# Hymba-style two-layer decoder step on 8 cores: low parts of layer 1's weights written into their raw slots, splits led by three tiles

## What was changed

Layer 1 keeps only the high parts in slots of their own, eight of them (three that are layer 0's high slots, two own ones, and the three low slots of layer 0). The low part is written over the raw half from which it is computed. So a raw slot comes free when TensorE has used the half, where it came free when the half had been split. The room of two former low slots becomes raw slots 15 and 16, which wait for layer 0's last product. In step m, layer 1 splits tile m + 3 in place of m + 2. The four turns of x into token order, with their copies to `x_tok`, are done two in tile 8 and two in tile 9, in place of one in each of tiles 8 to 11, and the first load over x stands at half 30 in place of 32.

```diff
--- before.py
+++ after.py
@@ -71,12 +71,13 @@
 HK = KT // 2
-RAW1, RAW2, RAW3 = 5, 10, 15
-RAW_FIRST = (0, 1, 2, 3, 4, 5, 6, 7, 0, 1, 2, 3, 8, 9, 4, 5, 6, 7, 0, 1, 2, 3, 8, 9, 4, 7, 0, 1, 2, 3, 8, 9)
-RAW_TURN = (10, 11, 12, 13, 14, 4, 7, 0, 1, 2, 3, 8, 9)
-HS = (3, 5)
-
-LEAD = (1, 2)
+RAW1, RAW2, RAW3, RAW4 = 5, 10, 15, 17
+RAW_FIRST = (0, 1, 2, 3, 4, 5, 6, 7, 15, 16, 0, 1, 2, 3, 8, 9, 4, 5, 6, 7, 15, 16, 0, 1, 2, 3, 8, 9, 4, 7)
+RAW_TURN = (10, 11, 12, 13, 14, 15, 16, 0, 1, 2, 3, 8, 9, 4, 7)
+HS = (3, 8)
+OWN_HI = 5
+
+LEAD = (1, 3)
 NZ = 4
@@ -157,6 +158,8 @@
 WHERE, SHARER = {}, {}
 _last = {}
 for _i, _at in enumerate(SPLITS):
+    if _at == (DEPTH - 1, Q0, 0):
+        _last.update({OWN_HI + _j: _last[_j] for _j in range(HS[0])})
     _slot = (_i if _at[0] == 0 else 2 * (_at[1] - Q0) + _at[2]) % HS[_at[0]]
     WHERE[_at], SHARER[_at] = _slot, _last.get(_slot)
@@ -200,7 +203,7 @@
     else:
         at(VS0 + 2, 4, ("rt", 0))
         for q in range(4):
-            at(Q0 + q, 8, ("xt", q))
+            at(Q0 + q // 2, 8 * (q % 2), ("xt", q))
     return plan
@@ -243,7 +246,7 @@
 def side_bank(l, kind, i):
-    return {"sc": 0, "sd": 1, "vt": i, "tp": 2, "ss": (2 + i, i)[l], "spt": 2, "spv": 3, "pm": (i + 1 - l) % 2, "sg": i % 2}.get(kind, 3)
+    return {"sc": 0, "sd": 1, "vt": i, "xt": i % 2, "tp": 2, "ss": (2 + i, i)[l], "spt": 2, "spv": 3, "pm": (i + 1 - l) % 2, "sg": i % 2}.get(kind, 3)
 PLANS = [side_plan(l) for l in range(DEPTH)]
@@ -270,9 +273,13 @@
             return ctx.enter_context(nc.semaphore(name))
-        x = sb("x", [P, KT, NCOL])
-        mix = sb("mix", [P, KT, NFMAX])
-        w = [sb(f"w{j}", [P, HK, P])[:, :, :] for j in range(RAW1)]
+        with ExitStack() as raw:
+
+            x = raw.enter_context(nc.sbuf_tensor("x", [P, KT, NCOL], F32))
+            mix = raw.enter_context(nc.sbuf_tensor("mix", [P, KT, NFMAX], F32))
+            w = [raw.enter_context(nc.sbuf_tensor(f"w{j}", [P, HK, P], F32)) for j in range(RAW1)]
+        x_low, mix_low = sb("x_low", [P, KT, NCOL], F32R), sb("mix_low", [P, KT, NFMAX], F32R)
+        w_low = [sb(f"w_low{j}", [P, HK, P], F32R)[:, :, :] for j in range(RAW1)]
         w_hi, w_lo = ([sb(f"{n}{j}", [P, HK, P], F32R) for j in range(HS[0])] for n in ("w_hi", "w_lo"))
         with ExitStack() as first:
@@ -284,9 +291,12 @@
         x_tok = h[0:NF[1], :, :].rearrange("p t n -> p (t n)")[:, 0:D]
         g_tok = sb("g_tok", [P, 2 * KT * (XB_LEAD + NF[1])])[0:NF[1], 0:D]
-        for parts, n in ((w_hi, "w_hi"), (w_lo, "w_lo")):
-            parts += [sb(f"{n}{j}", [P, HK, P], F32R) for j in range(HS[0], HS[1])]
-        sb("layer1_rest", [P, 2 * KT * NCOL - KT * NFMAX - 2 * KT * (XB_LEAD + NF[1]) - 2 * (HS[1] - HS[0]) * HK * P])
+        w_hi += [sb(f"w_hi{j}", [P, HK, P], F32R) for j in range(HS[0], OWN_HI)]
+        with ExitStack() as raw:
+
+            w_rest = [raw.enter_context(nc.sbuf_tensor(f"w{j}", [P, HK, P], F32)) for j in range(RAW3, RAW4)]
+        w_rest_low = [sb(f"w_low{j}", [P, HK, P], F32R)[:, :, :] for j in range(RAW3, RAW4)]
+        sb("layer1_rest", [P, 2 * KT * NCOL - KT * NFMAX - 2 * KT * (XB_LEAD + NF[1]) - 2 * (OWN_HI - HS[0]) * HK * P])
         cos, sin, rms, acc = (sb(n, [P, NCOL]) for n in ("cos", "sin", "rms", "acc"))
         turn_t = sb("turn", [P, 2, NCOL])
...
...
...
@@ -488,6 +504,10 @@
             else:
                 eng.wait_ge(z_ready, l * NB + n + 1)
+        def low(at):
+
+            return w_low[LANDS[at][0]] if at[0] else w_lo[WHERE[at]]
+
         def low_ready(eng, at):
             eng.wait_ge(w_split, SPLITS.index(at) + 1)
@@ -580,7 +600,7 @@
             def load_half(l, n, hf):
                 slot, _ = LANDS[(l, n, hf)]
                 before = BEFORE[(l, n, hf)]
-                if before in SPLITS:
+                if before in SPLITS and before[0] == 0:
                     low_ready(sp, before)
                 elif before:
@@ -588,6 +608,9 @@
                 elif RAW2 - 2 <= slot < RAW2:
                     sp.wait_ge(x_ready, KT)
+                elif slot >= RAW3:
+
+                    sp.wait_ge(z_ready, NB)
                 src = w_units[l, n, :, hf * HK * P:(hf + 1) * HK * P].rearrange("p (t c) -> p t c", c=P)
                 if (l, n, hf) == (0, 0, 0):
                     sp.dma_start(w[slot][:, 0:VS0, :], src[:, 0:VS0, :]).then_inc(w_first, 16)
@@ -669,7 +692,7 @@
                         for q in range(4):
                             b, turn = SIDE[(l, "xt", q)]
                             sp.wait_ge(side_full[b], turn + 1)
-                        low_ready(sp, (l,) + divmod(max(m for m, v in enumerate(RAW_FIRST) if v in (5, 6)), 2))
+                        used(sp, l, *divmod(max(m for m, v in enumerate(RAW_FIRST) if v in (5, 6)), 2))
                     if l == DEPTH - 1 and n == OUT0 + 8:
                         sp.wait_ge(group_done, group(OUT0))
@@ -877,7 +900,7 @@
                             pe.wait_ge(mix_ready, parts_done(l, k))
                         o = group_bank(n)[0:NCOL - c0, :]
-                        w_h, w_l = (v[slot][:, kk * 4:(kk + 1) * 4, :] for v in (w_hi, w_lo))
+                        w_h, w_l = (v[:, kk * 4:(kk + 1) * 4, :] for v in (w_hi[slot], low((l, n, hf))))
                         pe.matmul(o, hi, w_h, start=(k == 0), stop=False)
                         pe.matmul(o, hi, w_l, start=False, stop=False)
                         mm = pe.matmul(o, lo, w_h, start=False, stop=(k == KT - 1))
@@ -1234,10 +1257,10 @@
                         act.wait_ge(pool_in, 16 * NPOOL * (l + 1))
                         side.wait_full("pm", g)
                         side.freed(act.activation(mixes[l][:, 8 + g, 0:nf], side.bank("pm", g)[:, 0:nf], ACT.Copy, scale=pscale[:, g:g + 1]), "pm", g)
-                    q = m - Q0
-                    if l == DEPTH - 1 and 0 <= q < 4:
-                        side.wait_full("xt", q)
-                        side.freed(act.activation(x_tok[:, q * 4 * P:(q + 1) * 4 * P], side.bank("xt", q)[0:nf, :], ACT.Copy), "xt", q)
+                    for q in range(4):
+                        if l == DEPTH - 1 and m == Q0 + q // 2:
+                            side.wait_full("xt", q)
+                            side.freed(act.activation(x_tok[:, q * 4 * P:(q + 1) * 4 * P], side.bank("xt", q)[0:nf, :], ACT.Copy), "xt", q)
                     j = m - 9
                     if 0 <= j < s:
                         side.wait_full("ln", j)
@@ -1300,7 +1323,7 @@
                         dve.wait_ge(hi_first, 1)
                         dve.tensor_tensor(w_lo[0][:, 0:c, :], w[LANDS[at][0]][:, 0:c, :], w_hi[0][:, 0:c, :].bitcast(F32), ALU.subtract).then_inc(lo_first, 1)
                     dve.wait_ge(w_hi_ready, SPLITS.index(at) + 1)
-                    dve.tensor_tensor(w_lo[WHERE[at]][:, c:HK, :], w[LANDS[at][0]][:, c:HK, :], w_hi[WHERE[at]][:, c:HK, :].bitcast(F32), ALU.subtract
+                    dve.tensor_tensor(low(at)[:, c:HK, :], w[LANDS[at][0]][:, c:HK, :], w_hi[WHERE[at]][:, c:HK, :].bitcast(F32), ALU.subtract
                                       ).then_inc(w_split, 1)
             def split_mixer(l, i):
```

More of the change, by code:

```diff
@@ L330, in program @@
         vsz = sb("vsz", [P, 4, VS_LEAD + NFMAX])
-        vn = sb("vn", [P, 4, FEAT])
+        with ExitStack() as raw:
+            vn = raw.enter_context(nc.sbuf_tensor("vn", [P, 4, FEAT], F32))
+        vn_low = sb("vn_low", [P, 4, FEAT], F32R)
         stats, mv, rstd = sb("stats", [P, 4, 6]), sb("mv", [P, 4, 2]), sb("rstd", [P, 4])
@@ L344, in program @@
         sq = sb("sq", [P, 2, NCOL])
[L346 to L352, removed]
+        mix_flat, x_flat = ([t[:, :, :].rearrange("p t n -> p (t n)") for t in pair] for pair in ((mix, mix_low), (x, x_low)))
+        mixes = [mix[:, :, :], mix_flat[0][:, 0:KT * NF[1]].rearrange("p (t n) -> p t n", n=NF[1])]
+        w = [[w[j][:, :, :] for j in range(RAW1)], w_low]
+        for i, (xs, vs) in enumerate(((x, vn), (x_low, vn_low))):
+            w[i] += [xs[:, t:t + HK, 0:P] for t in (0, HK)] + [vs[:, 1:3, :].rearrange("p j (t c) -> p (j t) c", c=P)]
+            w[i] += [mix_flat[i][:, KT * NF[1] + j * HK * P:KT * NF[1] + (j + 1) * HK * P].rearrange("p (t c) -> p t c", c=P) for j in range(2)]
+            w[i] += [x_flat[i][:, j * HK * P:(j + 1) * HK * P].rearrange("p (t c) -> p t c", c=P) for j in range(RAW3 - RAW2)]
+            w[i] += [v[:, :, :] for v in (w_rest, w_rest_low)[i]]
+        w, w_low = w
+        w_hi += w_lo[0:HS[0]]
         sq_flat = sq[:, :, :].rearrange("p e n -> p (e n)")
@@ L364, in program @@
         w_first, hi_first, lo_first = sem("w_first"), sem("hi_first"), sem("lo_first")
-        w_landed = [sem(f"w_landed{j}") for j in range(RAW3)]
+        w_landed = [sem(f"w_landed{j}") for j in range(RAW4)]
         mask_in, tab_in, rot_in, ident_in, g_in, att_in, out_done, y_done = (sem(n) for n in (
```

## The computation

```python
for l in range(DEPTH):                       # DEPTH = 2
    h = rmsnorm(x, norm_pre[l])
    z = h @ w_in[l]                          # 2048 -> 5120 columns
    q, k, v, g_att, xb, g_pool, u, vs, g_sgu = split(z)
    A = sliding_window_attention(rope(q), rope(k), v, sinks)   # window 128, 4 KV heads
    B = causal_pooling(xb) @ pool_w          # windows 2/4/8/16
    C = u * spatial_gate(layernorm(vs))      # chunks of 128
    y = concat(A * silu(g_att), B * silu(g_pool), C * silu(g_sgu)) @ w_out[l]   # 2048 -> 2048
    x = x + rmsnorm(y, norm_post[l])
```

## The kernel as it stood

| what | value |
|---|---|
| median of 3 runs | 558.17 us (557.95 to 569.62) |
| profiled execution, its own time | 553.24 us |
| its span on the slowest core | 551.4 us (cores 544.2 to 551.4) |
| TensorE busy | 523.4 us (95%) |
| VectorE busy, ScalarE busy | 414.9 us (75%), 367.8 us (67%) |
| first and last matmul of layer 1's groups start at | 373.0 us, 542.6 us |
| one half split: high part (ScalarE), low part (VectorE) | 1054 ns, 1220 ns |
| starts of neighbouring 512-column matmuls of a half, six to a half | 0.23 us apart |
| loads: halves into w, into x, into mix, issue to landing | 6.7, 12.8, 11.8 us (medians) |

### Profiler output for the unedited kernel

One profiled execution on the slowest core, in us unless ns is written; L12 is line 12 of the kernel. 1 busy time (PEld: TensorE's weight loads), 2 busy tenths in 40 slices (PEclk: granted clock), 3 DMA queues, 4 the chain that ended last, 5 costly groups with the idle time before them and its releaser, 6 DMA issues.

```text
span 551.4 us, 9173 instructions; the slowest of 8 cores (544.2 to 551.4 us)
## 1 busy us (share of the span) xinstructions
PE 523.4 (95%) x3290; PEld 444.8 (81%) x3290; DVE 414.9 (75%) x783; ACT 367.8 (67%) x684; POOL 0.5 (0%) x8
## 2 busy tenths in 40 slices
PE   6999999999999999999999999999987988998994
PEld 6999999877878899999999999996554555665552
DVE  1888577967998767877666658656899896697885
ACT  3777587776667765666755546467667786687872
POOL 0000000000000000000000000000000000000000
PEclk9999999999999999999999999999989798999998
DMA  8978799876665588798989949899999998899982
GB/s 178 305 236 210 190 213 243 232 208 150 174 177 166 156 187 224 197 248 242 199 248 225 227 122 264 238 244 298 308 306 327 338 289 215 255 274 287 332 271 46
DMA packets 46740, 127.48 MB, mean 231 GB/s; under 512 B 8392, under 2 KB 16088, under 8 KB 46624
## 3 DMA queue, kind: packets, MB, share of 16 engines
q1 hardware_dynamic: 46464, 126.72, 83.6%
q10 hardware_dynamic: 232, 0.18, 0.2%
HBM read 125.63 MB, written 1.77 MB: 231 GB/s over the span
## 4 chain that ended last, share of the span: by engine, by line
PE 67%; DVE 15%; DMA 7%; ACT 6%; issue 4%; DVEq 0%; SPq 0%; ACTq 0%
PE z L902 21%; PE z L907 12%; DMA w<-in_w_units 7%; DVE w_lo L1303 7%; PE z L881 5%; PE z L883 5%; PE z L882 5%; PE z L899 5%; PE z L905 3%; PE z L906 3%; ACT w_hi L1007 2%; PE side L705 1%; ACT zz L1056 1%; DVE zz L1358 1%; PE side L710 1%
## 5 line engine op out<-in xcount | busy, mean ns | idle before, releaser
L1303 DVE TENSOR_TENSOR w_lo<-w,w_hi 128x1024 fp32r<-128x1024 f32 (+1 forms) x151 | 183.4, 1219 | 65.3 <-ACT w_hi L1007 63.3
L907 PE MATMUL z<-hs,w_lo 128*128 128x196 f32 (+3 forms) x768 | 200.8, 261 | 0.0
L902 PE MATMUL z<-hs,w_hi 128*128 128x392 f32 (+1 forms) x640 | 196.6, 371 | 2.3 <-DVE w_lo L1303 2.3
L1007 ACT ACTIVATE w_hi<-w 128x1024 fp32r<-128x1024 f32 (+1 forms) x151 | 158.4, 1051 | 48.1 <-PE z L907 24.7
L907 PEld LDWEIGHTS z<-hs,w_lo 128*128 128x128 f32 x768 | 146.9, 191 | 0.0
L902 PEld LDWEIGHTS z<-hs,w_hi 128*128 128x128 f32 x640 | 120.2, 188 | 8.4 <-issue 6.2
L881 PE MATMUL z<-w_hi,h 128*68 128x512 f32 (+1 forms) x128 | 54.1, 423 | 2.7 <-DVE w_lo L1303 2.7
L882 PE MATMUL z<-w_lo,h 128*68 128x512 f32 (+1 forms) x128 | 52.2, 408 | 0.0
L883 PE MATMUL z<-w_hi,h 128*68 128x512 f32 (+1 forms) x128 | 52.1, 407 | 0.0
L905 PE MATMUL z<-hs,w_hi 128*128 128x324 f32 (+1 forms) x128 | 39.3, 307 | 4.1 <-DVE w_lo L1301 4.1
L1303 DVE TENSOR_TENSOR w_lo<-x,w_hi 128x1024 fp32r<-128x1024 f32 x33 | 39.3, 1220 | 5.0 <-ACT w_hi L1007 4.7
(11 more groups left out here) (202 smaller groups left out, 769.2 us busy)
## 6 DMA issues: line engine op xcount, KB each, us to landing
w<-in_w_units SPq DMA_DIRECT2D x160, 512.0 KB, 6.7
x<-in_w_units SPq DMA_DIRECT2D x36, 512.0 KB, 12.8
mix<-in_w_units SPq DMA_DIRECT2D x18, 512.0 KB, 11.8
vn<-in_w_units SPq DMA_DIRECT2D x9, 512.0 KB, 11.4
x<-in_xt SPq DMA_DIRECT2D x7, 324.0 KB, 12.2
w<-in_w_units SPq DMA_DIRECT2D x2, 256.0 KB, 8.2
poolw<-in_pool_w SPq DMA_DIRECT2D x2, 256.0 KB, 7.2
lnp<-in_ln_g SPq DMA_DIRECT2D x2, 256.0 KB, 8.0
```

Of the source, the lines that this page charges most:

```text
L902: pe.matmul(out, hi, rhs(None), start=(i == 0), stop=False)
L907: return pe.matmul(out, lo, rhs(0), start=False, stop=(i == KT - 1))
L1007: act.activation(w_hi[WHERE[(l, n, hf)]][:, c:HK, :], w[slot][:, c:HK, :], ACT.Copy).then_inc(w_hi_ready, 1)
L1303: dve.tensor_tensor(w_lo[WHERE[at]][:, c:HK, :], w[LANDS[at][0]][:, c:HK, :], w_hi[WHERE[at]][:, c:HK, :].bitcast(F32), ALU.subtract).then ...
```

## Timing with the edit

Slower: a run takes 0.81% more time than it did.

The changed kernel takes 560.06 us (median of 16 runs) against 555.61 us of the kernel before (16 runs): the ratio is 1.0081, with a 95% interval of 1.0062 to 1.0101. It is slower by 0.8%, or 4.5 us. Medians here are of all executions; ratios, with their intervals, leave out those in which the cores of one die ran slower and at a lower clock.

A forecast was written before the change was run, and what follows sets the result against it. TensorE and the loads were taken as nearly even in layer 1's groups; half of 6 us of waits and 3 us of clock won, 1 to 2 us given back: 3 us less than 558.2, so 555 us, 548 to 561.

The forecast's parts named there:

- The term that was mis-sized: Layer 1's loads: about nine halves, 13 us, left for a landing of 12 to 13 us; 1 to 2 us given back.
- TensorE has six split halves in hand: Layer 1's groups: TensorE has six split halves ready when ScalarE's waits for loads grow; side work behind such splits comes late.
- The gains: Layer 1's groups: about 6 us of TensorE waits and 3 us of clock can be won, half of it realistically.
- ScalarE's waiting for a used slot: Eight high slots and a lead of three tiles remove most of ScalarE's 21.1 us of waiting for used slots.
- The two more raw slots: Slots 15 and 16 let two more halves load before layer 1's groups, where the DMA share is 0.88.
- The turns of x: The turns of x end two tiles sooner, which takes the 5.1 us hold off the load queue.
- The way to the other side: Loads limit splits from 380 to 440 us, attention results reach TensorE late, the clock falls after each wait: 563 us.

## Afterwards

### Why the prediction was wrong

The forecast was a small gain, 555 us against 558.2; the range of 548 to 561 us holds the 560.06 us measured, but the kernel became 0.8% slower (1.0062 to 1.0101), 4.5 us, and the sign was wrong. That the time lies in the range is partly luck: the 558.2 us were the median of three executions, and sixteen gave 555.61 us.

**The main cause.** A raw half of layer 1 now holds its slot until TensorE has used it, and is wanted by the split a tile earlier. Between the issue of a load and its split 9 halves are left where 13 were, and ScalarE, in program order, stands before loads that have not landed: 23.5 us per core, where it was 8.3 us. The late release, put alone into the old kernel, with its old lead of two tiles and its old slots, made it slower by 2.0% (interval 1.0 to 3.0), with the same 23.5 us of waits for loads. With the grouped loads cut to half their bytes in both, the new order was 1.5 us behind the old one on cores at a clock of 0.97 or more (548.0 against 546.5 us) and 0.9 us ahead on those at about 0.94.

**The term that was mis-sized.** The prediction said that nine halves, 13 us, would be left for a landing of 12 to 13 us, and that this would give back 1 to 2 us. The count of halves was right and the price was not: the late release alone cost the mean core 6.1 us (553.7 against 547.6), and the mean core of the changed kernel lost 4.1 us with all gains counted in. One typical room was set against one typical landing. But landings in this stage took 4 to 20 us on core 0 of the changed kernel, so that ScalarE found its half not landed 28 times in 96 per core, where with 13 halves of room it was 12 or 13 times. And a load that is issued late lands late: on core 0 the queue issued nothing from 375.4 to 381.8 us, that half landed at 389.1 us, and TensorE lost 2.1 us and then 4.25 us.

**"TensorE has six split halves in hand."** That cushion protects TensorE from late low parts only, and there it worked: its waits for them fell from 3.3 to 1.6 us per core. What stopped it instead was the copy of a finished group, which ScalarE makes behind the splits: up to 6.9 us per core, 4.2 us in the mean, where it had been 0.2 us. The prediction named such late side work and left it without a price. With that copy moved ahead of the waiting split, its waits fell to 1.2 us in the mean and the kernel took 1.16% more than the old one; but the splits, bunched behind the copy, held up VectorE, and TensorE's waits for the maxima of the sample scores (5.4 us) and for the low parts of the mixer's results (3.1 us) rose. That run doesn't tell what the copy's waits are worth by themselves.

**The gains.** Half of 6 us of waits and 3 us of clock was to be won. The waits for low parts lost 1.8 us, those for the maxima of the sample scores stayed (2.4 us before, 2.6 us after, per core), and with the copy's 4.2 us TensorE's waits went from 10.3 us to 11.9 us per core. Its mean clock went from 0.990 to 0.986, so nothing of the 3 us of clock came. As an estimate, the lower clock is worth 0.004 of 550 us, 2.4 us, and with the 1.6 us of waits that is 4.0 us, near the 4.1 us by which the mean core's span grew. Nor were the waits for low parts a matter of loads: with half the bytes the old kernel still had 3.7 us of them on two cores at a clock of 0.99. ScalarE's waiting for a used slot did fall, from 23.9 to 3.9 us per core, and no run shows a gain from it: it was slack of an engine that was ahead.

**The two more raw slots.** They filled the DMA share from 340 to 360 us, 0.88 to 0.98, as forecast. The head start was used up by 380 us: on core 0, 29 halves of layer 1 issued where the old kernel had 32.

**The turns of x.** Moving them took the 5.1 us hold off the load queue, and that was worth nothing: with the turns moved alone the old kernel took 1.0027 times its time (0.9989 to 1.0066). When the hold began, at 380 us, the old kernel had five to seven loads under way on each core, and its DMA share from 380 to 390 us was 0.94 or more. The changed kernel had two to five under way at that time.

**The way to the other side** was named, at 563 us, 4.8 us above the 558.2: ScalarE and VectorE in step with the landings and the results late. In kind that is what happened, and the 4.5 us lost are near its size; the result that came late first was the copy of a finished group.

**What stays open.** How much of the 4.5 us the third tile of lead costs by itself. With a lead of two tiles the mean core's span was 548.6 us, within 1.0 us of the old kernel on that chip, but the time, which is the slowest core's, was still 1.0065 of it (1.0027 to 1.0104), and this interval overlaps that of the changed kernel. The third tile and the late release take from the same room, and the runs don't divide it further.

### What to carry to other kernels

When a slot's release moves from one consumer to a later one, count the room between a load's issue and the first instruction that needs it, in pieces and in microseconds, and set it against the landing time under the load of that stage: here 13 pieces were enough, 11 cost 1 us per core, 9 cost 4 to 6 us. Take the longest landings of that stage and not the median: they were 20 us where the median was 13.5. More lead of a producer and more time of ownership both draw on that one room, even if two slots are added. The waiting of an engine that is ahead of the critical one was no gain to be won here. And where a late load stops one of several tasks in program order, moving one task ahead of it only made others late: the waits for the copy fell by 3 us and all waits of TensorE rose by 1.5 us.

### What the hardware showed that was not expected

The eight cores, which run the same program, are hurt unevenly: from 380 to 390 us the DMA share was between 0.55 and 0.98 in the changed kernel and between 0.94 and 1.02 before, and the spans spread from 544.0 to 558.5 us (before, 544.2 to 551.4). With little room the time is that of the unluckiest core, so a mean over cores can come back (1.0 us with a lead of two) while the kernel stays 0.65% slower.

Where the DMA engines were busy without a gap core 0 of the changed kernel got 309 to 353 GB/s (four windows of 10 us from 400 to 440 us). The Trainium skill, "DMA: Bandwidth & Descriptors", section "Where 436 GB/s comes from", gives about 358 GB/s as the limit of HBM for one core. These four windows lie below it, but as a bound on single windows the traces don't bear it out: with the lead of two tiles core 1 moved 393 GB/s from 430 to 440 us. Little speed was in reserve for the 6.3 us in which nothing was issued: as an estimate, 96 halves of 0.52 MB in 170 us want 297 GB/s, and the eight cores of the changed kernel got 321 GB/s in the mean of their full windows between 380 and 460 us, 8% more.
